# One pool of four PSUM banks, and P times V ahead of the units in the first step of a set

## The diff under test

The four banks form one pool. A program that runs when the kernel is built gives each unit, and each set's O and D, the free bank that was written longest ago; O and D keep theirs until the set's last step. A bank's next writer waits for the last reader of its last user. In the first step of a set (the very first one excepted) TensorE issues P times V and the denominators ahead of the step's units; in the other steps the order stays. The arithmetic stays as it is. Left out below: the readers of the banks, which take the bank's new name.

```diff
--- before.py
+++ after.py
@@ -410,9 +410,7 @@
     sqB = [in_xT(3, 0, 6144, 512).rearrange("p (n c) -> p n c", n=4), in_xT(1, 4, 2048, 512).rearrange("p (n c) -> p n c", n=4)]
     svB = [xT[:, 1, 4 + i, :].rearrange("p (n c) -> p n c", n=4) for i in range(2)]
     scores = [es.enter_context(nc.psum_tensor("scores%d" % i, [128, 2, 512], F32)) for i in range(2)]
-    bankO = es.enter_context(nc.psum_tensor("ps_o", [128, 512], F32))
-    bankD = es.enter_context(nc.psum_tensor("ps_d", [128, 512], F32))
-    bankU = [es.enter_context(nc.psum_tensor("ps_u%d" % i, [128, 512], F32)) for i in range(2)]
+    banks = [es.enter_context(nc.psum_tensor("ps_%d" % i, [128, 512], F32)) for i in range(4)]
 
 
     m_const = tally("const_in", 16)
@@ -498,7 +496,11 @@
 
     def held(st):
 
-        return st["kind"] in ("d16", "acc")
+        return (st[0] if isinstance(st, tuple) else st["kind"]) in ("d16", "acc")
+
+    def sums(st):
+
+        return [banks[ubank[("sum " + x, setkey(st))]] for x in "OD"]
 
     def gated(u):
 
@@ -518,12 +520,39 @@
         last_step[("B", st["T"]) if st["kind"] == "B" else ("A", st["j"])] = st["i"]
 
 
-    ubank, before, busy = {}, {}, [None, None]
-    turn = 0
-    for i, u in [(-1, u) for u in LEAD] + [(i, u) for i in range(NV) for u in units(i)]:
-        ubank[u], before[u] = turn, busy[turn]
-        busy[turn], turn = u, 1 - turn
-        m_un.add(u)
+    ubank, before = {}, {}
+    user, written, live = [None] * 4, [-4, -3, -2, -1], []
+
+    def take(u, now):
+
+        b = min((b for b in range(4) if b not in live), key=lambda b: written[b])
+        ubank[u], before[u] = b, user[b]
+        user[b], written[b] = u, now
+        return b
+
+    def sums_lead(i):
+
+        return 0 < i < NST and STEPS[i]["first"]
+
+    now = 0
+    for i in range(-1, NV):
+        for u in (LEAD if i < 0 else () if sums_lead(i) else units(i)):
+            now += 1
+            take(u, now)
+            m_un.add(u)
+        if 0 <= i < NST:
+            k = setkey(STEPS[i])
+            if STEPS[i]["first"]:
+                live = [take(("sum O", k), now)]
+                live.append(take(("sum D", k), now))
+            written[live[0]], written[live[1]] = now + 1, now + 2
+            now += 2
+            if STEPS[i]["last"]:
+                live = []
+            for u in (units(i) if sums_lead(i) else ()):
+                now += 1
+                take(u, now)
+                m_un.add(u)
 
     ALLU = [u for i in [-1] + list(range(NV)) for u in (LEAD if i < 0 else units(i))]
     ROPEU = [u for u in ALLU if u[0] in ("RQ", "RBQ")]
@@ -733,7 +762,17 @@
 
         w = before[u]
         if w:
-            if w[0] == "Q" and w[1] == 0 and w[2] < 4:
+            if w[0] == "sum O":
+                if held(w[1]):
+                    e.wait_ge(m_ao.sem, m_ao.at[w[1]])
+                else:
+                    e.wait_ge(m_f.sem, m_f.at[(w[1], "u" if w[1][0] == "B" else "uo")])
+            elif w[0] == "sum D":
+                if w[1][0] in ("A", "F16"):
+                    e.wait_ge(m_f.sem, m_f.at[(w[1], "ud")])
+                else:
+                    e.wait_ge(m_ao.sem, m_ao.at[(w[1], "d")])
+            elif w[0] == "Q" and w[1] == 0 and w[2] < 4:
                 e.wait_ge(m_ea.sem, m_ea.at[(w, "spare")])
             elif w[0] in ACTU:
                 e.wait_ge(m_ea.sem, m_ea.at[w])
@@ -745,7 +784,7 @@
                 e.wait_ge(m_sd.sem, m_sd.at[(w, 1)])
             else:
                 e.wait_ge(m_ed.sem, m_ed.at[(w, 0)])
-        return bankU[ubank[u]]
+        return banks[ubank[u]]
 
     def pe_sample_unit(e, u, seen):
 
@@ -908,13 +947,9 @@
                 e.wait_ge(m_v16.sem, m_v16.at[key])
                 if key != (0, 0):
                     e.wait_ge(m_v1.sem, m_v1.at[key])
-        prev, k = (STEPS[i - 1], setkey(STEPS[i - 1])) if st["first"] and i else (None, None)
-        if prev and prev["kind"] in ("A", "F16"):
-            e.wait_ge(m_f.sem, m_f.at[(k, "uo")])
-        elif prev and prev["kind"] == "B":
-            e.wait_ge(m_f.sem, m_f.at[(k, "u")])
-        elif prev:
-            e.wait_ge(m_ao.sem, m_ao.at[k])
+        bankO, bankD = sums(st)
+        if st["first"]:
+            pe_bank(e, ("sum O", setkey(st)))
         e.wait_ge(m_mk.sem, m_mk.at[i])
         p = pT[i % 3]
         for b, (c, n, kb, q) in enumerate(st["blocks"]):
@@ -927,10 +962,8 @@
                 else:
                     out = out[:, q * 128:(q + n) * 128]
                 e.matmul(out, lhsT=v_block(st, h, kb), rhs=rhs, start=(st["first"] and b == 0), stop=True, skip_group_check=True)
-        if prev and prev["kind"] in ("A", "F16"):
-            e.wait_ge(m_f.sem, m_f.at[(k, "ud")])
-        elif prev:
-            e.wait_ge(m_ao.sem, m_ao.at[(k, "d")])
+        if st["first"]:
+            pe_bank(e, ("sum D", setkey(st)))
         for b, (cols, q) in enumerate(st["dens"]):
             n = len(cols)
             step = cols[1] - cols[0] if n > 1 else 1
@@ -955,15 +988,17 @@
         for i in range(NV):
             if i + 2 < NST:
                 pe_scores(e, STEPS[i + 2], seen)
+            if sums_lead(i):
+                pe_pv(e, STEPS[i], seen)
             for u in units(i):
                 pe_unit(e, u, seen)
-            if i < NST:
+            if i < NST and not sums_lead(i):
                 pe_pv(e, STEPS[i], seen)
 
 
     def act_unit(e, u):
         kind, j, T, x = u
-        bank = bankU[ubank[u]]
+        bank = banks[ubank[u]]
         if kind in ("RQ", "RBQ"):
             n, b = ROPEU.index(u), rbB if kind == "RBQ" else rb
             e.wait_ge(m_un.sem, m_un.at[u])
...
```

More of the change, by code:

```diff
@@ L1126, in act_main @@
             st = ended(i)
+            if st:
+                bankO, bankD = sums(st)
             if st and st["kind"] == "acc":
```

## What the kernel has to compute

```python
def _band_partial(q, k, v):
    ...
    sc = jnp.einsum('nbqhgd,nbkhd->nbhgqk', qb, kk) * (HEAD_DIM ** -0.5)
    ...
    p = jnp.exp(sc - m[..., None])
    den = p.sum(-1)
    o = jnp.einsum('nbhgqk,nbkhd->nbqhgd', p, vv).reshape(n, L, hk, g, dh)
    ...
def _prompt_layer(x, w_in, sinks, w_o, ln_g, ln_b):
    ...
    qa, ka, va, ga, qb, kb, vb, gb = _project(x, pos, w_in)
    for _, d in DILATED_CONFIGS:
        m, den, o = _band_partial(_dilate(qa[:, :, :, None], d), _dilate(ka, d), _dilate(va, d))
        parts.append((_undilate(m, b, s, d), _undilate(den, b, s, d), _undilate(o, b, s, d)))
    oa = _merge(parts)
    ...
    y = _output(x, oa, ob, ga, gb, w_o, ln_g, ln_b)
```

## The kernel as it stood

| | before |
|---|---|
| time, median of 3 (lowest to highest) | 1029.62 us (1024.57 to 1041.24) |
| the profiled execution's own time | 1027.44 us |
| its span, slowest core | 1025.9 us |
| TensorE busy | 828.4 us (81%) |
| VectorE busy | 626.2 us (61%) |
| ScalarE busy | 608.8 us (59%) |
| mean granted TensorE clock, that core | 0.915 |
| chain that ended last, share of TensorE, DMA, VectorE, issue, ScalarE | 48%, 15%, 11%, 11%, 9% |
| P times V (`ps_o`, L929), idle before it | 48.1 us |
| projections (`ps_u`, L855), idle before them | 51.0 us |
| output projection (`ps_u`, L862), idle before it | 25.5 us |

### One profiled run, no edit

How to read it: one execution, slowest core, us unless ns; L and a number is a source line. 1 busy time by engine, 2 the same in 40 slices (tenths; PEclk the granted TensorE clock), 3 DMA queues, 4 the chain that set the end, 5 groups by cost and what they waited for, 6 DMA issues and landing times.

```text
span 1025.9 us, 25086 instructions; the slowest of 8 cores (1004.0 to 1025.9 us)
## 1 busy us (share of the span) xinstructions
PE 828.4 (81%) x8788; PEld 480.5 (47%) x8788; DVE 626.2 (61%) x1282; ACT 608.8 (59%) x989; POOL 50.9 (5%) x78
## 2 busy tenths in 40 slices
PE   2759669869989888788797988799998878888865
PEld 1545435635646546465374534354443434434322
DVE  0315236665775766667756545367665878776786
ACT  1436237756567665477667757567665546565662
POOL 1000000101010110000000000000000000000000
PEclk9979889998999899899899789899999989899888
DMA  9858842576694786765443418227342655542443
GB/s 156 153 131 189 156 108 63 76 163 125 165 147 86 127 154 143 161 119 103 85 125 95 101 51 211 92 63 192 112 140 93 166 161 130 149 133 80 144 141 129
DMA packets 139510, 131.25 MB, mean 128 GB/s; under 512 B 63244, under 2 KB 119836, under 8 KB 137468
## 3 DMA queue, kind: packets, MB, share of 16 engines
q1 hardware_dynamic: 108764, 104.78, 36.7%
q0 software_dynamic: 30624, 24.88, 18.2%
HBM read 115.74 MB, written 37.83 MB: 150 GB/s over the span
## 4 chain that ended last, share of the span: by engine, by line
PE 48%; DMA 15%; DVE 11%; issue 11%; ACT 9%; SPq 4%; DVEq 0%; ACTq 0%; POOL 0%; POOLq 0%
PE ps_u L855 16%; PE ps_u L867 11%; PE ps_u L862 7%; PE scores L891 5%; PE ps_o L929 4%; DMA pkva<-arena 4%; DMA arena<-ca 3%; PE ps_d L945 3%; DMA t_v<-arena 3%; ACT arena L1078 2%; DMA arena<-wA 2%; DMA arena<-arena 2%; DVE arena L1469 1%; DVE arena L1383 1%; SPq L1588 1%
## 5 line engine op out<-in xcount | busy, mean ns | idle before, releaser
L855 PE MATMUL ps_u<-xT_sb,arena 128*128 128x512 bf16 x1024 | 262.2, 405 | 51.0 <-DMA xT_sb<-xT 21.4
L1078 ACT ACTIVATE arena<-scores 128x1024 bf16<-128x1024 f32 (+1 forms) x236 | 238.2, 1015 | 57.8 <-PE scores L891 56.2
L1383 DVE TENSOR_TENSOR arena<-arena 128x1024 bf16<-128x1024 bf16 (+1 forms) x236 | 160.3, 683 | 104.8 <-ACT arena L1078 103.2
L855 PEld LDWEIGHTS ps_u<-xT_sb,arena 128*128 128x128 bf16 x1024 | 97.5, 102 | 175.3 <-issue 87.0
L867 PE MATMUL ps_u<-arena,xT_sb 128*128 128x128 bf16 x2560 | 166.0, 226 | 13.1 <-ACT arena L1023 4.0
L867 PEld LDWEIGHTS ps_u<-arena,xT_sb 128*128 128x128 bf16 x2560 | 153.4, 101 | 25.7 <-issue 23.2
L862 PE MATMUL ps_u<-arena 128*128 128x512 bf16 x512 | 124.6, 393 | 25.5 <-DVE arena L1441 9.9
L929 PE MATMUL ps_o<-arena 128*64 128x128 bf16 (+1 forms) x1616 | 103.9, 247 | 48.1 <-DVE arena L1399 19.4
L891 PE MATMUL scores<-arena 64*128 64x128 bf16 (+1 forms) x1616 | 112.5, 257 | 20.2 <-DMA arena<-t_rotb 12.9
L929 PEld LDWEIGHTS ps_o<-arena 128*64 128x64 bf16 x1616 | 56.9, 115 | 118.5 <-issue 113.9
L1067 ACT COPY arena<-ps_u 128x512 f32<-128x512 f32 x64 | 37.6, 588 | 125.7 <-PE ps_u L855 120.3
(11 more groups left out here) (146 smaller groups left out, 839.6 us busy)
## 6 DMA issues: line engine op xcount, KB each, us to landing
arena<-ca SPq DMA_DIRECT2D x48, 256.0 KB, 5.4
arena<-x SPq DMA_DIRECT2D x21, 512.0 KB, 5.1
y<-arena SPq DMA_DIRECT2D x21, 512.0 KB, 3.0
arena<-c_CS SPq DMA_DIRECT2D x16, 512.0 KB, 5.1
xT_sb<-xT POOLq DMA_DIRECT2D x8, 1024.0 KB, 12.7
pkva<-arena SPq DMA_DIRECT2D x32, 256.0 KB, 4.0
arena<-t_v SPq DMA_DIRECT2D x15, 512.0 KB, 5.6
arena<-ca POOLq DMA_DIRECT2D x48, 128.0 KB, 5.9
```

Of the source, the lines that this page charges most:

```text
L855: mm = e.matmul(bank[:, :], lhsT=w[:, kc, c:c + 128], rhs=rhs, start=(kc == 0), stop=(kc == 7))
L1078: e.activation(out=pT[i % 3][:, :, lo:], in_=scores[i % 2][:, :, lo:], func=AF.Exp, scale=0.125).then_inc(m_ex.sem, 1)
L1383: e.tensor_tensor(out=p, in0=p, in1=m, op=ALU.mult).then_inc(m_mk.sem, 1)
```

## On the chip

Slower: a run takes 3.5% more time than it did.

The changed kernel takes 1065.28 us (median of 4, 1063.46 to 1067.17) against 1027.09 us for the kernel before (median of 4, 1023.83 to 1041.24): a ratio of 1.0352, 95% interval 1.0296 to 1.0407 (the two medians alone give 1.037). It is 3.5% slower. The profiled execution has a span of 1061.9 us on its slowest core; each core's engines ran the same work as before.

What follows compares the result with a forecast made beforehand. The prediction took TensorE, busy for 81% of the span, to set the pace. From 1029.6 us it took 20 for removed waits, added 10 for mixer B's units and 2 for V rows: 1021.6, so about 1021 us, range 1005 to 1037.

Steps and rivals of the forecast that it cites:

- TensorE sets the pace and waits in program order: Whole span: TensorE is busy for 81% and, where idle, waits in program order for a bank, mask or transfer.
- 31.9 us of waits before P times V go, 20 us are kept: Before a new set's P times V: waits of 19.4, 8.4 and 4.1 us for old O's readers go; about 20 kept.
- A new set's O and D land in banks that are mostly emptied by then: At each new set: O and D take the last units' two banks, mostly emptied, which removes the 31.9 us of waits.
- In mixer B the first unit waits 0.9 us for the old O, 28 us in all, of which 10 count: First steps in mixer B: some 0.9 us for the final multiply, times 32 sets up to 28 us, counted as 10.
- The wait for V rows adds 2 us: The one 11.7 us wait for V rows now stands ahead of that step's units, adding about 2 us.
- The way named as the strongest to end slower: Every mixer B set pays its full 0.9 us, 28 us; mixer A keeps a third of its gain, 11 us: 1047 us.
- the 7 in 100: Whole kernel: the chance of 0.07 given to ending slower by over 2%.

Runs made afterwards that it cites:

- the pool alone: The changed kernel with its four-bank pool, but units ahead of P times V in every step: 1018.11 us, ratio 0.9889 to the kernel before.
- the order alone: The kernel before with P times V ahead of the units in each first step except the very first, banks as before: 1099.11 us, ratio 1.0666.

## Afterwards

### Why the prediction was wrong

The main cause of the 3.5%: in the first step of a set the units now need the banks of the old O and D, right behind P times V, before these banks are emptied. In mixer B the final multiply that empties O comes only at the end of a chain of gate unit, copy and exponential. In mixer A's sets of one step ScalarE and VectorE still read the units ahead of O and D. In mixer B this is 36.3 us of waits on the final multiply (4.1 us before); with that multiply no longer reading O the kernel fell from 1065.3 to 1047.1 us, and mixer B from 383.3 to 367.9 us. In mixer A it is the sets of one step: with these left out of the new order, a kernel with the pool that had the new order in mixer A alone fell from 1.36% above the kernel before to 0.43% below it.

The prediction was 1021 us, in a range of 1005 to 1037. Point by point:

- "TensorE sets the pace and waits in program order": right. VectorE's and ScalarE's busy times did not move, and the time followed TensorE's waits, whose mean over the cores rose from 181 to 207 us (and TensorE's own busy time, from 821.8 to 831.8 us, medians of the cores, with the same matmuls).
- "31.9 us of waits before P times V go, 20 us are kept": right in kind, too large in size. With the pool alone and the old order the waits on the readers of the old O fell from 30.2 to 7.9 us (means of the cores), but the kernel gained only 1.1%, some 11 us: the wait for masks rose from 3.1 to 9.4 us and that for exponentials from 4.0 to 7.2 us (means of the cores). Those engines were as late as before, and their next result was waited for.
- "A new set's O and D land in banks that are mostly emptied by then": this step failed, for sets of one step. There, with one unit in a step, the pool's turn comes round within two steps, and the new D has the old O's bank. ScalarE copied that O only after reading the unit that TensorE now issues later. The prediction counted mixer A as all gain, from one timeline, in mixer B. It lost 18.0 us in the change, with the new order there alone the kernel was 2.5 points above the one with the pool and the old order, and moving ScalarE's copies ahead of the unit's read in the twelve dilation-16 sets gave 1.2 points of these back.
- "In mixer B the first unit waits 0.9 us for the old O, 28 us in all, of which 10 count": the mechanism was right and the size was not. The waits were 1.25 us each (36.3 us in 29), and mixer B was 20.1 us longer than with the pool and the old order (383.3 against 363.2). That 18 of 28 us would hide behind other waits had no row behind it; some 16 of the 36 us did.
- "The wait for V rows adds 2 us": no such cost shows. The waits on V rows were 2.4 us before and 0.2 us after (means of the cores); the 11.7 us were one core's single event.
- The way named as the strongest to end slower, 1047 us with mixer B's 28 us paid in full and mixer A keeping 11 us, had the right mechanism for mixer B and got mixer A's sign wrong: and even this way ended only 1.7% slower. So no way that leads beyond 2% was named for the 7 in 100.

The sum by what was measured: 1027 us, less 11 us for the pool, plus some 20 us for the order in mixer B and 25 us for it in mixer A (the 2.5 points above), is 1061 us; the change took 1065.3 us. Some of mixer A's 25 us stays unexplained: the marks of the profiles put mixer A's loss at 18.3 us (573.7 against 555.4), and with the one-step sets back in the old order 0.7 points were left over the pool alone, a difference that the intervals of the two kernels do not part from nothing. In one stretch of that kernel the same matmuls took 3.36 us longer at a granted clock of 0.88 in place of 0.93, with 1.35 us more of idle time, and what lowered the clock was not found.

### What to carry to other kernels

Giving a buffer to a different user need not remove a wait; it can hand the wait to whoever is issued next on the old buffer. With the old order the pool did remove waits (30.2 us became 7.9 us); with P times V first, 4.1 us became 36.3 us on the units. Ask for each new neighbour how long after its issue the last reader ends, and what lies between. When one engine's program order is turned round, look whether its readers' order has to turn too: here ScalarE's old order behind TensorE's new one cost 4 to 5 us per three steps in two places, and turning it gave these back. VectorE's order was not turned in any run. And test the two halves of such a change apart: the pool alone gave 1.1%, the order alone cost 6.7%.

### What the runs showed of the hardware

A wait of 3.78 us on TensorE was followed by a stretch with a granted clock of 0.55, in which eight matmuls took 3.27 instead of 1.89 us. Within the span, the time at the lower clock was 187 us in the change against 160 us before (medians of the cores, added up from the trace's clock records), and TensorE was busy 831.8 against 821.8 us (medians) with the same matmuls. So part of a moved wait shows up as longer matmuls and not as idle time. The reverse was seen too: in a stretch of 52 us in which TensorE idled only 1.35 us more, the same 638 matmuls took 47.87 instead of 44.51 us, at a granted clock of 0.88 instead of 0.93. And one and the same mixer A took 573.7 to 578.1 us in three kernels' profiles; in one of its stretches the shortest took 48.6 us with 7.9 us at the lower clock, the others some 52 us with 12 us at it.
